# Norm sums with the squares stationary, root and reciprocal on two columns, and a spread through TensorE

### What does this kernel compute?

```python
def rms_norm(x, w):
    xf = x.astype(jnp.float32)
    y = xf * lax.rsqrt(jnp.mean(xf * xf, axis=-1, keepdims=True) + NORM_EPS)
    return (y * w.astype(jnp.float32)).astype(x.dtype)
...
h = h + rms_norm(block_out, w_post)      # the norm that ends a block
y = rms_norm(h, w_pre)                   # the norm that begins the next one
```

### What was edited?

The squares become stationary, 128 tokens at a time, and one column of ones moves, so the sums land as two columns with the tokens on the partitions. Root and reciprocal work on 128 x 2. VectorE multiplies the two columns into two 128 x 128 identities, and a matmul with the matrix of ones spreads that diagonal back over all partitions, into PSUM, from where the multiplications read it. The identity is moved ahead of the ones in the constants, so the first load brings it too.

```diff
+def token_sums(m, bank, tiles, first, last):
+    for k, x in enumerate(tiles):
+        for tt in range(2):
+            ins = m.nc.tensor.matmul(m.ps[:, bank + tt, 0:1], x[:, tt * P:(tt + 1) * P], m.const("ones")[:, 0:1],
+                                     start=first and k == 0, stop=last and k == len(tiles) - 1)
+    return ins
...
 class Post: ... def total(self, pe, q):
-        for k in range(n):
-            ins = m.nc.tensor.matmul(m.ps[:, 0, 0:T], m.const("ones"), self.sq[q][:, k, :], start=q == 0 and k == 0, stop=q == 3 and k == 3)
-        return ins
+        return token_sums(m, 0, [self.sq[q][:, k, :] for k in range(n)], q == 0, q == 3)
...
 class Lead:
-        self.inv = m.tmp[:, 1, 0:2, :]
+        self.inv = [m.ps[:, 6 + n, 0:T] for n in range(2)]
+        self.column = [m.tmp[:, 1, 2, 2 * n:2 * n + 2] for n in range(2)]
+        self.diagonal = [m.tmp[:, 1, n, :].rearrange("p (a b) -> p a b", a=2) for n in range(2)]
...
     def pe(self, pe):
+        def spread(i):
+            pe.wait_ge(*self.turned.at(i + 1))
+            mm(self.inv[i], m.const("ones"), self.diagonal[i].rearrange("p a b -> p (a b)"), start=True, stop=True)\
+                .then_inc(*self.spread.up())
...
             post.total(pe, 3).then_inc(*self.sums.up())
+            spread(0)
         if self.ada is not None:
             ada_part(0)
...
         for q in range(4):
             pe.wait_ge(*self.squares.at(n + q + 1))
-            ins = total(1, [self.squared(q)[:, k, :] for k in range(4)], q == 0, q == 3)
+            ins = token_sums(m, 2, [self.squared(q)[:, k, :] for k in range(4)], q == 0, q == 3)
         ins.then_inc(*self.sums.up())
+        spread(n)
...
     def act(...):
-            root_mean(m, m.ps[:, 0, 0:T], self.inv[:, 0, :], D).then_inc(*self.root.up())
+            root_mean(m, m.ps[:, 0:2, 0], self.column[0], D).then_inc(*self.root.up())
...
-        root_mean(m, m.ps[:, 1, 0:T], self.inv[:, 1, :], D).then_inc(*self.root.up())
+        root_mean(m, m.ps[:, 2:4, 0], self.column[n], D).then_inc(*self.root.up())
...
     def dve(...):
+        def invert(i):
+            column = self.column[i]
+            dve.wait_ge(*self.root.at(i + 1))
+            done(dve, nc.vector.reciprocal(column, column), m.dve_step)
+            nc.vector.tensor_tensor(self.diagonal[i], bcast(m.const("ident"), 2), column.unsqueeze(2).broadcast_to([P, 2, P]), ALU.mult)\
+                .then_inc(*self.turned.up())
+            dve.wait_ge(*self.spread.at(i + 1))
...
-            done(dve, nc.vector.reciprocal(self.inv[:, 0, :], self.inv[:, 0, :]), m.dve_step)
+            invert(0)
...
-        done(dve, nc.vector.reciprocal(self.inv[:, 1, :], self.inv[:, 1, :]), m.dve_step)
+        invert(n)
```

More of the change, by code:

```diff
@@ L931, in constants @@
     c = {}
+    c["ident"] = np.eye(P)
     c["ones"] = np.ones((P, P))
     c["eps"] = np.tile(np.array([[EPS, LN_EPS, np.pi / 2, 0.0]]), (P, 1))
-    c["ident"] = np.eye(P)
     c["head_ones"] = (head[:, None] == head[None, :])
@@ L1167, in __init__ @@
         self.m, self.post, self.weight, self.x, self.shift, self.landed, self.ada = m, post, weight, x, shift, landed, ada
-        self.inv = m.tmp[:, 1, 0:2, :]
-        names = ("squares", "mean_sums", "root", "scaled", "added", "normed", "x_high", "x_ready", "ada_summed", "ada_scaled")
+        self.inv = [m.ps[:, 6 + n, 0:T] for n in range(2)]
+        self.column = [m.tmp[:, 1, 2, 2 * n:2 * n + 2] for n in range(2)]
+        self.diagonal = [m.tmp[:, 1, n, :].rearrange("p (a b) -> p a b", a=2) for n in range(2)]
+        names = ("squares", "mean_sums", "root", "scaled", "added", "normed", "x_high", "x_ready", "ada_summed", "ada_scaled",
+                 "diagonal_ready", "root_spread")
         (self.squares, self.sums, self.root, self.scaled, self.added, self.normed, self.high, self.ready, self.ada_summed,
-         self.ada_scaled) = (m.sig(n) for n in names)
+         self.ada_scaled, self.turned, self.spread) = (m.sig(n) for n in names)
     def first(self):
@@ L1288, in ada_part @@
                     nc.vector.tensor_tensor(ada[:, 32:48], ada[:, 32:48], m.second("g_post_2"), ALU.mult)
+        def invert(i):
[5 more added lines that the diff above has]
+            dve.wait_ge(*self.spread.at(i + 1))
         if post is not None:
-            dve.wait_ge(*self.root.at(1))
-            done(dve, nc.vector.reciprocal(self.inv[:, 0, :], self.inv[:, 0, :]), m.dve_step)
+            invert(0)
             for q, at in enumerate(QUARTERS):
@@ L1296, in dve @@
                 x = post.src[:, at, :]
-                done(dve, nc.vector.tensor_tensor(x, x, bcast(self.inv[:, 0, :], 4), ALU.mult), m.dve_step)
+                done(dve, nc.vector.tensor_tensor(x, x, bcast(self.inv[0], 4), ALU.mult), m.dve_step)
                 if q == 0 and post.reloaded is not None:
@@ L1323, in norm @@
             x = self.x[:, QUARTERS[q], :]
-            nc.vector.tensor_tensor(x, x, bcast(self.inv[:, 1, :], 4), ALU.mult).then_inc(*self.normed.up())
+            nc.vector.tensor_tensor(x, x, bcast(self.inv[n], 4), ALU.mult).then_inc(*self.normed.up())
         if post is None:
@@ L1332, in dve @@
                 ins.then_inc(*self.scaled.up())
-        dve.wait_ge(*self.root.at(n + 1))
-        done(dve, nc.vector.reciprocal(self.inv[:, 1, :], self.inv[:, 1, :]), m.dve_step)
+        invert(n)
         norm(0)
```

### What did one profiled run look like?

How to read it: one execution, slowest core, us unless ns; L and a number is a source line. 1 busy time by engine, 2 the same in 40 slices (tenths; PEclk the granted TensorE clock), 3 DMA queues, 4 the chain that set the end, 5 groups by cost and what they waited for, 6 DMA issues and landing times. The chain is left out here.

```text
span 3980.2 us, 60907 instructions
## 1 busy us (share of the span) xinstructions
PE 3676.9 (92%) x25724; PEld 3264.4 (82%) x25724; DVE 2032.0 (51%) x2013; ACT 1772.9 (45%) x1860; POOL 1734.3 (44%) x824
## 2 busy tenths in 40 slices
PE   8898899899999998898999799999998989889988
PEld 7788888688888887787888688888887788878877
DVE  5647522655555555646542555555555442344464
ACT  4416434544444444415444544443445345444433
POOL 0426565499992000325656399995000055440000
PEclk9899899999999999998999899999998999999999
DMA  5423335477775554423435477775554634335543
GB/s 189 139 63 123 119 123 193 142 243 243 236 240 180 185 188 132 143 66 112 130 120 164 148 239 242 246 235 188 190 183 156 192 109 122 112 124 186 167 157 120
DMA packets 378828, 655.47 MB, mean 165 GB/s; under 512 B 13713, under 2 KB 189921, under 8 KB 377745
## 3 DMA queue, kind: packets, MB, share of 16 engines
q1 hardware_dynamic: 363248, 596.98, 46.3%
q0 software_dynamic: 15392, 55.79, 4.1%
HBM read 645.37 MB, written 6.29 MB: 164 GB/s over the span
## 5 line engine op out<-in xcount | busy, mean ns | idle before, releaser
L214 PE MATMUL ps<-x_parts,w_hi 128*128 128x512 f32 x6160 | 2189.7, 400 | 95.1 <-DVE x_parts L1313 25.1
L215 PE MATMUL ps<-x_parts,w_lo 128*128 128x256 f32 x6160 | 1737.5, 282 | 0.0
L214 PEld LDWEIGHTS ps<-x_parts,w_hi 128*128 128x128 f32 x6160 | 1169.3, 190 | 383.0 <-issue 71.4
L193 DVE TENSOR_TENSOR w_lo<-weight_ring,w_hi 128x2048 fp32r<-128x2048 f32 x392 | 951.1, 2427 | 1039.1 <-ACT w_hi L185 1039.1
L185 ACT ACTIVATE w_hi<-weight_ring 128x2048 fp32r<-128x2048 f32 (+1 forms) x412 | 787.7, 1912 | 1169.6 <-PE ps L215 1110.3
L215 PEld LDWEIGHTS ps<-x_parts,w_lo 128*128 128x128 f32 x6160 | 1177.5, 191 | 0.0
L604 PE MATMUL ps<-x_parts,w_hi 128*128 128x256 f32 x2592 | 783.6, 302 | 67.4 <-ACT arena L622 33.5
L605 PE MATMUL ps<-x_parts,w_hi 128*128 128x256 f32 x2592 | 749.0, 289 | 0.0
L606 PE MATMUL ps<-x_parts,w_lo 128*128 128x256 f32 x2592 | 747.5, 288 | 0.0
L604 PEld LDWEIGHTS ps<-x_parts,w_hi 128*128 128x128 f32 x2592 | 513.0, 198 | 99.1 <-issue 58.9
L555 POOL TENSOR_TENSOR w_lo<-weight_ring,w_hi 128x1024 fp32r<-128x1024 f32 (+1 forms) x152 | 373.9, 2460 | 354.8 <-ACT w_hi L552 347.5
(11 more groups left out here) (405 smaller groups left out, 2847.5 us busy)
## 6 DMA issues: line engine op xcount, KB each, us to landing
weight_ring<-in_w_in SPq DMA_DIRECT2D x212, 1024.0 KB, 5.2
weight_ring<-in_w_ffn_gate SPq DMA_DIRECT2D x88, 1024.0 KB, 5.3
weight_ring<-in_w_ffn_up SPq DMA_DIRECT2D x88, 1024.0 KB, 5.3
weight_ring<-in_w_ffn_down SPq DMA_DIRECT2D x88, 1024.0 KB, 5.2
spare<-in_w_ada POOLq DMA_DIRECT2D x96, 512.0 KB, 4.5
weight_ring<-in_w_out SPq DMA_DIRECT2D x32, 768.0 KB, 4.6
weight_ring<-in_w_out SPq DMA_DIRECT2D x24, 1024.0 KB, 5.1
weight_ring<-in_w_br_a SPq DMA_DIRECT2D x8, 1024.0 KB, 5.1
```

Of the source, the lines that this page charges most:

```text
L193: (ops or core.nc.vector).tensor_tensor(core.w_lo[:, g % 2, at], core.ring[:, (self.start + g) % RING, at], core.w_hi[:, g % 2, at].bitcas ...
L214: mm(out, hi, core.x_parts[:, x, :, :].rearrange("p a t -> p (a t)"), start=first, stop=False)
L215: return mm(out[:, 0:T], lo, core.x_hi[:, x, :], start=False, stop=last)
```

### What were the times without the change?

| what | value |
|---|---|
| median time, 3 runs | 3991.57 us |
| profiled execution, its time | 3982.06 us |
| its span | 3980.2 us |
| TensorE busy | 3676.9 us (92%) |
| VectorE busy | 2032.0 us (51%) |
| ScalarE busy | 1772.9 us (45%) |
| mean granted TensorE clock | 0.96 |

### What was predicted before the run?

In a lead the weight stream stands still, so the norm's chain is paid in full, ten times. 4 x 4.5 + 2 + 2 gave about 22 us of loss; less a chance of a rising clock, 4011 us, range 3982 to 4024.

### What happened to the run time?

New time over old: 1.0087, so slower.

The kernel became slower, by under 1% but clear of the noise. The change takes 4023.29 us (median of 4 runs, 4018.73 to 4026.56) against 3991.24 us before (4 runs); the measured ratio is 1.0087, with a 95% interval of 1.0074 to 1.0101; the two medians alone give 1.0080. The profiled execution after has a span of 4024.7 us, the one before had 3980.2 us.

What follows compares the result with a forecast made beforehand.

Steps and rivals of the forecast that it cites:

- the sum of 22 us: Loss over the leads: 4 x 4.5 us, plus 2 us for the first lead, plus 2 us for closing norms.
- the closing norms: The five norms that end a block: each may lose 0.4 us, 2 us in the sum.
- the modulation products: No term in the sum; their 24 weight loads in 2.89 us only served as the price, 0.12 us each.
- the first lead: The first lead may lose 2 us, given without a breakdown.
- one-column strings don't hold the clock: TensorE's clock fell 2.4 us after the last wide sum with or without a one-column string, so it was expected low.
- The price per record: One-column records of the sums: an estimated 0.23 us each at the low clock, 0.12 us at full clock.
- The four opening norms behind a closing one: 64 one-column records at low clock take 15 us, some 5 us later in each lead; summed as 4 x 4.5.
- a draw: Sums of four tiles: 16 one-column records take 1.9 us at full clock against 2.01 us for 8 wide ones.
- The saving of 0 to 0.7 us in the chain of root, reciprocal and spread: Per norm, about 2.3 us becomes about 1.6 us at full clock, near 2.3 us at half clock.
- the chance of a rising clock: Rival: one-column records keep or raise the clock, ten chains save 0.7 us, 3984 us; chance of faster 0.14, same 0.31.

Runs made afterwards that it cites:

- the three other kernels that were run: The changed kernel with wide matmuls added in TensorE's waits, 4049.4 us; with 128 columns moving, 3982.77 us; with the five opening norms put back as before, 4001.05 us.

### Why was the prediction right in its mechanism and short in its size?

The main cause of the loss is TensorE's clock. Below, a norm that ends a block is called closing, one that begins a block opening, and wide sums are those of before, with 256 columns moving. One-column records leave it at half speed (0.50, 1.2 GHz), or let it fall there, and at that clock they take nearly twice as long. In the changed kernel 16 of them took 1.86 us at a granted clock of 1.00 and 3.49 us at 0.50, a few microseconds apart; an opening norm's 64 records ran for 13.81 us at 0.50 to the end, where 32 records of 256 columns had raised the clock on the way and taken 9.18 us. The proof is the run in which 128 columns of ones move in place of one: same weight loads, more output, and the kernel took 3982.77 us in place of 4023.29, ratio 0.9993 (0.9982 to 1.0005) to the kernel before. The loss of about 32 us stands in the six leads, the stretches between weight streams (32.5 us by the two profiled executions), and it is gone there (-1.3 us).

The Trainium skill, page "TensorE: Matmul & The Clock Gate", section "What's actually happening", says that "the default state is throttled, and activity releases the throttle". The trace agrees for the wide sums, under which the clock rose from 0.50 to 1.00; under a string that kept TensorE busy with one column at a time it did not rise in 13.81 us.

What failed is the size of three terms in the sum of 22 us: the closing norms, put at 2 us in all, lost 5.8; the modulation products, put at nothing, cost 5.0; and the first lead, put at 2 us, lost 5.2. Point by point:

- That one-column strings don't hold the clock was right. It was read from the trace of before, where the clock fell 2.4 us after the last wide sum both with and without such a string behind it. That the two delays were equal was in part luck: in the same trace the clock stayed up 4.4 us after the last wide sum of the second lead's opening norm (738.75 to 743.1), with nothing behind it. The price per record was read well too: 0.23 us forecast, 13.81 / 64 = 0.216 us measured, against 0.116 us (1.86 / 16) at full clock.
- The four opening norms behind a closing one were put at 4.5 us each, for 64 records that outlast their data at the low clock. From the last squares to the root they lost 4.65, 3.62, 4.63 and 3.14 us, 16 us in place of 18: the right size.
- The first lead was put at 2 us and lost 5.2. Its string took 13.78 us, the pace of the low clock, although its rows print a granted clock of 1.00; the prediction doesn't say what its 2 us is made of. Of the 5.2 us, 1.2 are later squares, which waited for the input to land. That this comes of the longer first load of constants isn't shown: with the same constants, the three other kernels that were run had their last squares 0.2, 0.5 and 1.0 us later than before, counted from the first.
- The closing norms were put at 0.4 us each and lost 1.2 on average, 5.8 us together. The step that failed is "a draw" for four tiles: it took the sums of the last tiles at full clock, 1.9 us against 2.0, but after the change they ran at the low clock and took 3.5 to 3.6 us. In the second lead the clock was down before them and stayed down, where the wide sums of before had raised it again; in the fifth it fell in the gap before them. Three norms lost 1.58 us and two 0.55, since there other work of ScalarE had held the root back already.
- Missing from the sum was the new order on TensorE, though the prediction quotes the very records it concerns: the 24 one-column records of the modulation products (matrix-vector products in the third and fifth lead) now stand behind the spread, run at the low clock in 5.46 us in place of 2.89, and VectorE waits 2.43 us for them. From the first to the last squares these two leads lost 2.5 us each, 5 us together. Order and clock were not tried apart; with 128 columns moving, where the clock was up more, 1.1 us of the 5 was left.
- The saving of 0 to 0.7 us in the chain of root, reciprocal and spread was right. At half clock nothing is left of it (2.25 against 2.31 us, of which the spread is 1.23). With the clock up, in the run with 128 columns, it is 0.6 us: from the root to the first matmul of the product the second lead took 5.43 us, before 6.01.

So the terms of 22 us became 32.5, and the prediction shaved its own sum to 4011 us for the chance of a rising clock, which didn't come in the changed kernel. The measured 4023.29 us lies at the upper edge of the range of 3982 to 4024, and by the ratio, 1.0087 x 3991.24 = 4026 us, just beyond it.

What stays open: the stretches of product between leads differ by up to 6.8 us within one pair of executions, and whether a part of that follows from the change can't be told from single traces. The one behind the third lead was 3.8 to 8.1 us longer in all four kernels with the change or part of it than in the one trace of before. Putting TensorE to wide work in its waits did not show the changed form at full clock as a whole: the added work cost more than it gave, 4049.4 us.

### What carries over to other kernels?

Before turning a matmul so that one column moves, look at the granted clock under it and around it, and at what else on TensorE runs in its wake: a stretch of such records can cost nearly twice its full-clock price (3.49 us against 1.86 here), and so can what stands behind it. Moving more columns than are needed can be the cheaper form, as 128 columns were here against one (3982.77 against 4023.29 us), though it came out no more than level with the wide sums of before. And a small reciprocal is not free of the road to it: what root and reciprocal gave (1.8 us a norm) went into the diagonal, the spread and their waits, all but 0.6 us at full clock, and all of it at half.

### What did the runs show of the hardware?

More output in less time: 64 fp32 records with 128 columns moving took 9.25 us, with one column 13.81 us, since the granted clock rose from 0.50 to 1.00 under the former. The pace was the same at either level of the clock: 6 to 7 records in a stretch of 1 us at 0.50, and 10 to 12 at 1.00, with either width.

A TensorE without a gap did not by itself bring the clock up: with wide matmuls added between the one-column strings it was busy from 1524.3 to 1561 us at a granted clock of 0.50.

The granted clock printed for the start of an execution is not to be trusted. Busy time in stretches of 2 us, of the changed kernel, in its first lead and the product behind it:

```profile
16.00:18.00 2.00, 2.00 (x11) 2.00 (x11) 0.00 (x0) 0.00 (x0) 0.00 (x0) 1.00 1.05 389
...
30.00:32.00 2.00, 2.00 (x7) 1.71 (x7) 2.00 (x3) 1.06 (x1) 0.00 (x0) 1.00 0.87 334
...
38.00:40.00 2.00, 2.00 (x13) 1.72 (x12) 0.00 (x0) 1.89 (x1) 0.00 (x0) 1.00 0.16 59
```

All three print 1.00, but 11 one-column records in 2 us and 7 of the product's matmuls are the pace of the half clock elsewhere, and 13 that of the full one. That the clock was low there is argued from the pace; no record of the trace says it.
